# A mixer-preparation stage on one core: the order of the vector and matrix queues is rewritten from head by head to one head ahead

## The chip, the cores and the metric

The kernel runs on one core of a Trainium2 chip. The metric is the device time of one launch in microseconds (us), taken as the median of several executions. The trace that is read below comes from one execution of its own, recorded by the hardware profiler. The engines are named as the profile names them: PE is the matrix engine (TensorE), PEld its weight loads, DVE the vector engine, ACT the scalar engine, POOL GpSimd, SP the engine that issues most transfers.

## The reference, cut to what matters

The reference is two transformer-like blocks in a row over 512 tokens of width 2048. The second block has a gated delta mixer with 8 heads of width 128 over 768 tokens (256 of context and 512 of the sequence), worked in 12 chunks of 64 tokens and in both directions. Before the recurrence, each head needs, per chunk:

```python
g = jnp.cumsum(g, axis=-1)
decay = jnp.exp(jnp.where(tril, g[..., :, None] - g[..., None, :], -jnp.inf))
kb = k * beta[..., None]
lmat = jnp.where(strict, jnp.einsum('bhncd,bhnsd->bhncs', kb, k) * decay, 0.0)
attn = jnp.where(tril, jnp.einsum('bhncd,bhnsd->bhncs', q, k) * decay, 0.0)
k_tail = k * jnp.exp(g_last[..., None] - g)[..., None]
q_head = q * jnp.exp(g)[..., None]
```

with q and k normalised first. The triangular systems built from `lmat` and the other operands are written to device memory and used by later stages.

## The kernel before, in words

The program is a row of stages with a barrier of all engines after each. The stage that the change touches is `delta_prep` (tiles named `gprep_...`), which handles the 8 heads of the delta mixer one after another. It begins after the second input projection and ends before the preparation of the other mixer (tiles `rprep_...`). Nothing of it overlaps another stage.

Each engine has a queue written out by hand in `delta_prep`; semaphores tie the queues together. Per head i the pieces are:

- PE `broadcast(i, d)`: the cumulative gates of direction d are spread over 128 partitions into the PSUM tile `ps_c`. There is one `ps_c`, so each broadcast waits until ACT has read the one before it (`eg_out`).
- DVE `differences(i, d)`: three operations that read `ps_c` and write `em`, `tail` and `total`. ACT `from_start(i, d)` then takes the exponential of `ps_c` into `eg`.
- PE `scales(i)`: the inverse norms of q and k are spread into the PSUM tile `ps_b`. It waits for `n_ok` of head i-1, that is for the end of `weights(i-1)`, which reads `ps_b` last.
- DVE `scale_keys(i)`: waits for `norms` (the end of `scales(i)`) and writes the normalised keys and queries `kq`, two operations.
- PE `products(i)`: the products of keys with keys and queries, 24 matmuls into `ps_b`, after `kq_ok`.
- PE `turn_values(i)`: 24 matmuls that transpose the values into `ps_t`, after `k_out` of head i-1. ACT `values_out(i)` copies them out.
- PE `turn_keys(i)`: the same for the keys, into the same `ps_t`, after `v_out(i)`. DVE `tails(i)` reads it, writes the last part of the output tile `ob` and releases `k_out`.
- DVE `hold(i)`: masks `em`. ACT `exponentials(i)` follows it, after the store of head i-2 has landed.
- DVE `heads(i, d)`: `kq` times `eg`, one operation of 1536 columns for each direction.
- DVE `weights(i)`: six operations that end in `nb`, reading the products from `ps_b`, and then `n_ok`.
- SP `store(i)`: after `k_out`, `ob` goes to `g_scr` and `nb` to `systems`. SP `load(i)`: the inputs, three heads ahead.

DVE operations go through a helper, so most of them stand at line L2323 of the profile, and each waits for the one before it (`dchain`). The head tiles `kq`, `em`, `eg`, `tail`, `total`, `nb` and `ob` have two buffers, `x` has three, and `ps_t`, `ps_b` and `ps_c` one.

In the kernel before, DVE runs `differences(i, 0)`, `tails(i-1)`, `scale_keys(i)`, `heads(i, 0)`, `differences(i, 1)`, `hold(i)`, `heads(i, 1)`, `weights(i)`. PE runs `broadcast(i, 0)`, `turn_keys(i-1)`, `scales(i)`, `broadcast(i, 1)`, `products(i)`, `turn_values(i)`.

Of the kernel before, what the change touches and what calls it, by code (L numbers as in the profile page):

```python
# [21 lines left out]
P = 128  # L22
# [20 lines left out]
C = 64  # L43
NCH = TA // C
NCC = TC // C
GH, GD = 8, 128
# [2233 lines left out]
G_CH, G_TOK = 2 * C + 1, C + 2 * GD + 1  # L2280
# [4 lines left out]
class DeltaPrep:  # L2285
# [158 lines left out]
        self.tt(self.kq[:, u, 0:T // C, 1, :], self.chunks(self.x[:, i % 3, 0, 0:T]), self.chunks(self.ps_b[:, 0:T]))  # L2444
        dve.sem_inc(self.s["kq_ok"], 1)

    def heads(self, dve, i, d):

        u = i % 2
        if i >= 2 and d == 0:  # L2450

            dve.wait_ge(self.stored[u], 48 * (i // 2))
        dve.wait_ge(self.s["eg_out"], 2 * i + d + 1)
        self.tt(self.ob[:, u, :, G_CH * d:G_CH * d + 2 * C].rearrange("p c (j t) -> p c j t", t=C), self.kq[:, u],
                self.eg[:, u, d].unsqueeze(2).to_broadcast([P, NCH, 2, C]))

    def weights(self, dve, i):
        u, em = i % 2, self.em[:, i % 2]
# [59 lines left out]
def delta_prep(nc, k, p2, norms, gates_scr, g_scr, systems):  # L2518


    with Stage(nc, "gprep") as st:
        m = DeltaPrep(nc, st, k, p2, norms, gates_scr, g_scr, systems)
        with nc.Block() as block:
            @block.sync
            def _(sp):
                for i in range(3):
                    m.load(sp, i)
                for i in range(GH):
                    if i + 3 < GH:
                        m.load(sp, i + 3)  # L2530
                    m.store(sp, i)
                m.finish(sp)

            @block.tensor
            def _(pe):
                m.turn_gates(pe)
                for i in range(GH):
                    m.broadcast(pe, i, 0)
                    if i > 0:
                        m.turn_keys(pe, i - 1)  # L2540
                    m.scales(pe, i)
                    m.broadcast(pe, i, 1)
                    m.products(pe, i)
                    m.turn_values(pe, i)
                m.turn_keys(pe, GH - 1)

            @block.scalar
            def _(act_e):
                m.start_act(act_e)
                for i in range(GH):  # L2550
                    m.from_start(act_e, i, 0)
                    m.from_start(act_e, i, 1)
                    m.exponentials(act_e, i)
                    m.values_out(act_e, i)

            @block.vector
            def _(dve):
                m.start(dve)
                for i in range(GH):
                    m.differences(dve, i, 0)  # L2560
                    if i == 0:
                        m.select(dve)
                    else:
                        m.tails(dve, i - 1)
                    m.scale_keys(dve, i)
                    m.heads(dve, i, 0)
                    m.differences(dve, i, 1)
                    m.hold(dve, i)
                    m.heads(dve, i, 1)
                    m.weights(dve, i)  # L2570
                m.tails(dve, GH - 1)


HC = C // 2
# [829 lines left out]
class HeadOutputs:  # L3404
# [53 lines left out]
    def select(self, dve):  # L3458

        nc, link, ident = self.nc, self.g.link, self.k.ident  # L3460
        link(nc.vector.tensor_copy(self.sel[0], ident[0:GH, 0:GH].unsqueeze(2).to_broadcast([GH, GH, P])))
        heads = self.sel[1].rearrange("p t (h n) -> p (t h) n", n=RD)
        link(nc.vector.tensor_copy(heads, ident[0:RH, 0:RH].unsqueeze(2).to_broadcast([RH, RH, RD])))
        dve.sem_inc(self.s["ready"], 1)
# [374 lines left out]
```

## Time and profile before

| | |
|---|---|
| median of 3 executions | 4095.8 us (4090.21 to 4097.6) |
| time of the profiled execution | 4095.8 us |
| its span, first to last instruction | 4094.1 us |
| mean granted PE clock | 0.923 |
| PE busy | 3566.2 us (87%) |
| DVE busy | 2123.4 us (52%) |
| stretch of the trace in which the stage lies | 2660 to 2825 us |

The profiled execution's time is 1.7 us longer than its span, and equals the median. Start times in the trace are counted from the start of the span. A row of the timeline can stand for several instructions in a row; its second number then spans them. "Granted clock" is a share of full speed: 1.00 is 2.4 GHz, 0.50 is 1.2 GHz, and a value between is a mean over both.

### The profile page before, as it was taken

Reading aid. Unit: us, or ns where it says so; the run is one execution under the profiler, and the core shown is the slowest. Engines: PE = TensorE matmul, PEld = TensorE weight load, DVE = VectorE, ACT = ScalarE, POOL = GpSimd, SP = SyncE. Lnnn points to the kernel's source line nnn. Section 1 sums busy time; section 2 is a strip of 40 time slices with the busy share of each in tenths; the row PEclk is TensorE's granted clock in tenths of the full one; section 3 lists DMA queues with packets and bytes.
Section 4 is the critical chain, followed back from the end, with each engine's and each line's share of the span. In section 5 each row is a group of like instructions: output and inputs, shape, how many; then the busy total and the mean of one; then the engine's idle time right before and its main releaser. Section 6 shows DMA issues by size and latency. Waiting matters only on the chain. (4 is left out here: it accounts for less than half of the span.)

```text
span 4094.1 us, 63954 instructions
## 1 busy us (share of the span) xinstructions
PE 3566.2 (87%) x28192; PEld 2840.0 (69%) x28192; DVE 2123.4 (52%) x2296; ACT 676.6 (17%) x1103; POOL 788.0 (19%) x819
## 2 busy tenths in 40 slices
PE   6999999999998989799999999985566446878898
PEld 3777777777887878688888888763455435777476
DVE  2577777733335555554543542285788544311464
ACT  2122222312000001211110100022233101221100
POOL 0111111111000000061024062002757665000000
PEclk8999999999999999899999999987788768788799
DMA  9444444444233453222222233276467698665143
GB/s 390 151 150 148 161 145 144 156 178 160 102 125 122 164 196 109 103 85 85 99 97 85 93 114 116 88 246 217 129 200 208 186 217 195 159 198 171 54 170 108
DMA packets 290470, 616.56 MB, mean 151 GB/s; under 512 B 117497, under 2 KB 184177, under 8 KB 258449
## 3 DMA queue, kind: packets, MB, share of 16 engines
q1 hardware_dynamic: 186736, 427.49, 31.7%
q0 software_dynamic: 21936, 95.56, 7.2%
q10 hardware_dynamic: 81520, 89.42, 6.6%
q8 instruction: 222, 3.64, 0.4%
q14 instruction: 56, 0.45, 0.0%
HBM read 472.02 MB, written 140.39 MB: 150 GB/s over the span
## 5 line engine op out<-in xcount | busy, mean ns | idle before, releaser
L180 PE MATMUL front_ps<-b_hT,p_wb 128*128 128x512 f32 x4224 | 979.2, 392 | 6.8 <-PEq L94 6.8
L180 PEld LDWEIGHTS front_ps<-b_hT,p_wb 128*128 128x128 f32 x4224 | 789.9, 188 | 187.3 <-issue 20.6
L1770 PE MATMUL in_ps<-b_hT,in_wb 128*128 128x512 f32 (+1 forms) x3264 | 750.8, 391 | 13.3 <-DVE in_wb L1757 13.3
L1770 PEld LDWEIGHTS in_ps<-b_hT,in_wb 128*128 128x128 f32 (+1 forms) x3264 | 607.1, 187 | 148.1 <-DVE in_wb L1757 13.5
L1755 DVE CAST in_wb<-in_raw 128x2048 fp32r<-128x2048 f32 (+1 forms) x68 | 82.6, 1215 | 536.4 <-PE in_ps L1770 531.5
L168 DVE CAST p_wb<-p_raw 128x2048 fp32r<-128x2048 f32 x88 | 108.0, 1227 | 430.3 <-PE front_ps L180 419.0
L811 POOL DMA_DIRECT2D front_mwb<-in_w_ada x128 | 101.4, 797 | 794.3 <-PE front_mps L821 789.4
L1770 PEld LDWEIGHTS in_ps<-b_hc,in_wb 128*128 128x128 f32 (+1 forms) x1728 | 211.4, 189 | 3.2
L1770 PE MATMUL in_ps<-b_hc,in_wb 128*128 128x256 f32 (+1 forms) x1728 | 212.6, 283 | 0.0
L170 DVE TENSOR_TENSOR p_wb<-p_raw,p_wb 128x2048 fp32r<-128x2048 f32 x88 | 201.8, 2293 | 3.0
L1209 PE MATMUL mid_ps<-mid_wb,b_hT 128*128 128x512 f32 x768 | 178.3, 393 | 13.7 <-DVE mid_wb L1194 13.7
L1079 PE MATMUL merge_ps<-b_hT,merge_wb 128*128 128x512 f32 x768 | 178.5, 395 | 12.5 <-DVE merge_wb L1067 10.1
L1209 PE MATMUL last_ps<-last_wb,last_pair 128*128 128x512 f32 x768 | 177.2, 393 | 11.3 <-DVE last_wb L1194 11.3
L478 DVE SCALAR_TENSOR_TENSOR bf_both<-front_up,front_taps,bf_both 128x512 f32<-128x512 f32 x240 | 180.4, 752 | 11.8
L1079 PEld LDWEIGHTS merge_ps<-b_hT,merge_wb 128*128 128x128 f32 x768 | 146.2, 191 | 44.8 <-DVE merge_wb L1067 10.5
L1209 PEld LDWEIGHTS last_ps<-last_wb,last_pair 128*128 128x128 f32 x768 | 146.2, 190 | 43.5 <-issue 12.9
L1757 DVE TENSOR_TENSOR in_wb<-in_raw,in_wb 128x2048 fp32r<-128x2048 f32 (+1 forms) x68 | 173.9, 2557 | 2.3
L1209 PEld LDWEIGHTS mid_ps<-mid_wb,b_hT 128*128 128x128 f32 x768 | 144.6, 189 | 43.9 <-issue 14.1
L2005 POOL TENSOR_TENSOR in_mdx<-in_mx 128x255 f32<-128x255 f32 (+9 forms) x53 | 59.1, 1114 | 526.7 <-ACT in_mx L1982 524.5
L2604 POOL TENSOR_TENSOR rprep_sn<-rprep_sn 96x62 f32<-96x62 f32 (+15 forms) x124 | 140.0, 1129 | 9.7
L2602 POOL TENSOR_TENSOR rprep_sn<-rprep_sn 96x62 f32<-96x62 f32 (+15 forms) x124 | 132.5, 1068 | 9.7
L1788 POOL MEMSET in_gper_row<- 128x2 f32 x1 | 0.1, 100 | 679.3 <-POOLq L94 679.3
(446 smaller groups left out, 4756.9 us busy)
## 6 DMA issues: line engine op xcount, KB each, us to landing
p_raw<-in_w_in_tiles SPq DMA_DIRECT2D x88, 1024.0 KB, 6.1
in_raw<-in_w_in_tiles SPq DMA_DIRECT2D x67, 1024.0 KB, 4.8
front_mwb<-in_w_ada POOLq DMA_DIRECT2D x128, 512.0 KB, 5.0
r_scr<-rprep_ob ACTq DMA_DIRECT2D x16, 2694.0 KB, 14.1
scan_rops<-r_scr SPq DMA_DIRECT2D x24, 1796.0 KB, 11.3
open_wb<-in_w_ada_groups SPq DMA_DIRECT2D x32, 1024.0 KB, 11.2
g_scr<-gprep_ob SPq DMA_DIRECT2D x8, 3474.0 KB, 11.4
merge_raw<-in_w_branch_units SPq DMA_DIRECT2D x32, 512.0 KB, 4.6
```

What stands on the lines that cost most here:

```text
L168: nc.vector.tensor_copy(self.wb[:, n % 2, 0], self.raw[:, n % 2]).then_inc(self.high_ok, 1)
L170: nc.vector.tensor_tensor(self.wb[:, n % 2, 1], self.raw[:, n % 2], self.wb[:, n % 2, 0].bitcast(F32), ALU.subtract).then_inc(self.w_split, 1)
L180: last = self.nc.tensor.matmul(self.ps[:, n % 2, :], self.wb[:, n % 2, x, kt, :], self.hT[:, y, kt, :], start=kt == term == 0, stop=kt == ...
L478: link(nc.vector.scalar_tensor_tensor(acc, u[:, j:j + T], self.taps[:, i, j:j + 1], acc, ALU.mult, ALU.add))
L811: pool.dma_start(self.wb[:, m % 2], w[m % 4, :, :, c:c + self.COLS]).then_inc(self.w_in[m % 2], 16)
L1079: last = self.nc.tensor.matmul(self.ps[:, u, :], self.wb[:, u, x, kt, :], self.pair[:, y, j, kt, :], start=kt == n == 0, stop=kt == self.C ...
L1209: last = self.nc.tensor.matmul(self.bank(i), self.pair[:, x, q * self.KQ + kt, t * P:(t + 1) * P], self.wb[:, n % 2, y, kt, :], start=q == ...
L1755: nc.vector.tensor_copy(high, raw).then_inc(self.high_ok, 1)
L1757: nc.vector.tensor_tensor(low, raw, high.bitcast(F32), ALU.subtract).then_inc(self.w_split, 1)
L1770: last = self.nc.tensor.matmul(self.ps[0:width, n % 3, first:end], self.wb[:, n % 2, x, kt, 0:width], h[:, y, kt, :], start=kt == term == ...
L2602: link(ops.tensor_tensor(t, y[:, :, a, j:j + 1].to_broadcast([BATCH, 2, na, ni]), y[:, :, j:j + 1, after].to_broadcast([BATCH, 2, na, ni]) ...
L2604: link(ops.tensor_tensor(y[:, :, a, after], y[:, :, a, after], t, ALU.subtract))
```

## The change

The queues of the stage are reordered. DVE computes `differences` (and `hold`) of head i+1 between the other operations of head i, and does `tails(i)` right after `weights(i)`. The two `heads` operations of a head are issued together, behind one wait for both exponentials. PE does `products(i)` and `turn_keys(i)` first, and then `broadcast(i+1, 1)`, `scales(i+1)`, `turn_values(i+1)` and `broadcast(i+2, 0)`. ACT keeps its order (its loop is only written otherwise), and SP's queue is untouched. No operation is added, removed or resized.

```diff
-    def heads(self, dve, i, d):
+    def heads(self, dve, i):
         u = i % 2
-        if i >= 2 and d == 0:
+        if i >= 2:
             dve.wait_ge(self.stored[u], 48 * (i // 2))
-        dve.wait_ge(self.s["eg_out"], 2 * i + d + 1)
-        self.tt(self.ob[:, u, :, G_CH * d:G_CH * d + 2 * C].rearrange("p c (j t) -> p c j t", t=C), self.kq[:, u],
-                self.eg[:, u, d].unsqueeze(2).to_broadcast([P, NCH, 2, C]))
+        dve.wait_ge(self.s["eg_out"], 2 * i + 2)
+        for d in range(2):
+            self.tt(self.ob[:, u, :, G_CH * d:G_CH * d + 2 * C].rearrange("p c (j t) -> p c j t", t=C), self.kq[:, u],
+                    self.eg[:, u, d].unsqueeze(2).to_broadcast([P, NCH, 2, C]))
...
                 m.turn_gates(pe)
-                for i in range(GH):
-                    m.broadcast(pe, i, 0)
-                    if i > 0:
-                        m.turn_keys(pe, i - 1)
-                    m.scales(pe, i)
-                    m.broadcast(pe, i, 1)
-                    m.products(pe, i)
-                    m.turn_values(pe, i)
-                m.turn_keys(pe, GH - 1)
+                m.broadcast(pe, 0, 0)
+                for i in range(-1, GH):
+                    if i >= 0:
+                        m.products(pe, i)
+                        m.turn_keys(pe, i)
+                    if i + 1 < GH:
+                        m.broadcast(pe, i + 1, 1)
+                        m.scales(pe, i + 1)
+                        m.turn_values(pe, i + 1)
+                    if i + 2 < GH:
+                        m.broadcast(pe, i + 2, 0)
...
                 m.start(dve)
-                for i in range(GH):
-                    m.differences(dve, i, 0)
-                    if i == 0:
+                for i in range(-1, GH):
+                    if i >= 0:
+                        m.scale_keys(dve, i)
+                    if i + 1 < GH:
+                        m.differences(dve, i + 1, 0)
+                    if i < 0:
                         m.select(dve)
-                    else:
-                        m.tails(dve, i - 1)
-                    m.scale_keys(dve, i)
-                    m.heads(dve, i, 0)
-                    m.differences(dve, i, 1)
-                    m.hold(dve, i)
-                    m.heads(dve, i, 1)
-                    m.weights(dve, i)
-                m.tails(dve, GH - 1)
+                    if i >= 0:
+                        m.heads(dve, i)
+                    if i + 1 < GH:
+                        m.differences(dve, i + 1, 1)
+                        m.hold(dve, i + 1)
+                    if i >= 0:
+                        m.weights(dve, i)
+                        m.tails(dve, i)
```

## Rows read from the trace of the kernel before

**Rows 1.** Page: busy time, share of the span and instructions of each engine.

```profile
PE 3566.2 (87%) x28192; PEld 2840.0 (69%) x28192; DVE 2123.4 (52%) x2296; ACT 676.6 (17%) x1103; POOL 788.0 (19%) x819
```

**Rows 2.** Busy time by stretch; after the engines: granted clock, DMA share, GB/s.

```profile
2660.00:2825.00 165.00, 127.33 (x1312) 91.62 (x1312) 127.39 (x152) 36.37 (x49) 0.00 (x0) 0.84 0.72 246
2691.00:2809.00 118.00, 103.71 (x1104) 75.41 (x1102) 107.98 (x126) 30.70 (x42) 0.00 (x0) 0.91 0.79 272
```

**Rows 3.** Timeline of DVE: start, duration, line, operation, count, idle before.

```profile
2670.04 0.95 DVE L2323 TENSOR_TENSOR gprep_em<-gprep_ps_c,gprep_gb 64x768 f32<-64x768 f32 x1 [2.11 <-PE gprep_ps_c L2374]
...
2689.86 0.96 DVE L2323 TENSOR_TENSOR gprep_nb<-gprep_ps_b,gprep_em 128x768 f32<-128x768 f32 x1
...
2707.77 0.95 DVE L2323 TENSOR_TENSOR gprep_em<-gprep_ps_c,gprep_gb 64x768 f32<-64x768 f32 x1
...
2709.26 1.76 DVE L2323 TENSOR_TENSOR gprep_ob<-gprep_ps_t,gprep_tail 128x1536 f32<-128x1536 f32 x1
2711.24 1.67 DVE L2323 TENSOR_TENSOR gprep_kq<-gprep_x,gprep_ps_b 128x768 f32<-128x768 f32 x2 [0.22 <-DVE gprep_ob L2323]
...
2716.45 0.96 DVE L2323 TENSOR_TENSOR gprep_em<-gprep_em,all_gmask 128x768 f32<-128x768 f32 x1
2717.56 1.76 DVE L2323 TENSOR_TENSOR gprep_ob<-gprep_kq,gprep_eg 128x1536 f32<-128x1536 f32 x1
...
2723.54 0.96 DVE L2323 TENSOR_TENSOR gprep_nb<-gprep_ps_b,gprep_em 128x768 f32<-128x768 f32 x1
2724.64 0.95 DVE L2323 TENSOR_TENSOR gprep_em<-gprep_ps_c,gprep_gb 64x768 f32<-64x768 f32 x1
...
2807.91 0.96 DVE L2323 TENSOR_TENSOR gprep_nb<-gprep_ps_b,gprep_em 128x768 f32<-128x768 f32 x1
```

**Rows 4.** Timeline of PE in the stage, heads 0 and 2 and head 3's scales.

```profile
2672.86 2.07 PE L2384 MATMUL gprep_ps_b<-gprep_inv,gprep_n_sel 32*128 32x512 f32 x2 [2.86 <-DVEq L2353]
...
2677.42 2.08 PE L2373 MATMUL gprep_ps_c<-gprep_gT,gprep_g_sel 128*128 128x512 f32 x2
...
2680.28 3.74 PE L2394 MATMUL gprep_ps_b<-gprep_kq 128*64 128x128 f32 x48
...
2707.73 1.12 PE L2384 MATMUL gprep_ps_b<-gprep_inv,gprep_n_sel 32*128 32x512 f32 x2 [1.22 <-DVEq L2470]
...
2713.46 4.21 PE L2394 MATMUL gprep_ps_b<-gprep_kq 128*64 128x128 f32 x48
2717.51 2.79 PE L2416 MATMUL gprep_ps_t<-all_ident,gprep_x 128*64 128x128 f32 x48
2720.22 1.13 PE L2373 MATMUL gprep_ps_c<-gprep_gT,gprep_g_sel 128*128 128x512 f32 x2
2721.18 0.59 PE L2374 MATMUL gprep_ps_c<-gprep_gT,gprep_g_sel 128*128 128x256 f32 x2
2721.90 2.84 PE L2403 MATMUL gprep_ps_t<-all_ident,gprep_kq 128*64 128x128 f32 x48
2724.67 1.12 PE L2384 MATMUL gprep_ps_b<-gprep_inv,gprep_n_sel 32*128 32x512 f32 x2
...
2726.49 0.59 PE L2386 MATMUL gprep_ps_b<-gprep_inv,gprep_n_sel 32*128 32x256 f32 x2
```

**Rows 5.** Busy time and granted clock (0.50) of a short stretch.

```profile
2674.00:2677.00 3.00, 3.00 (x6) 1.21 (x4) 0.00 (x0) 0.00 (x0) 0.00 (x0) 0.50 0.02 5
```

**Rows 6.** Timeline of ACT: an exponential of the gates, and the copy of the values.

```profile
2671.48 0.81 ACT L2484 ACTIVATE gprep_eg<-gprep_ps_c 128x768 f32<-128x768 f32 x1 [9.18 <-DVEq L2431]
...
2720.34 1.46 ACT L2500 ACTIVATE gprep_ob<-gprep_ps_t 128x1536 f32<-128x1536 f32 x1 [1.47 <-PE gprep_ps_t L2416]
```

**Rows 7.** Timeline of SP: the last transfers of the stage.

```profile
2811.27 6.51 SPq L2510 DMA_DIRECT2D systems<-gprep_nb  x2
```

**Rows 8.** Transfers of the stage: KB each, median us to landing.

```profile
g_scr<-gprep_ob SPq DMA_DIRECT2D x8, 3474.0 KB, 11.4
systems<-gprep_nb SPq DMA_DIRECT2D x16, 192.0 KB, 11.7
```

More of the change, by code:

```diff
@@ L2549, in _ @@
                 m.start_act(act_e)
-                for i in range(GH):
[L2551 to L2554, printed above, removed]
+                for i in range(-1, GH):
+                    if i + 1 < GH:
+                        m.from_start(act_e, i + 1, 0)
+                        m.from_start(act_e, i + 1, 1)
+                        m.exponentials(act_e, i + 1)
+                        m.values_out(act_e, i + 1)
             @block.vector
@@ L2558, in _ @@
                 m.start(dve)
-                for i in range(GH):
-                    m.differences(dve, i, 0)
-                    if i == 0:
-                        m.select(dve)
-                    else:
-                        m.tails(dve, i - 1)
-                    m.scale_keys(dve, i)
-                    m.heads(dve, i, 0)
-                    m.differences(dve, i, 1)
-                    m.hold(dve, i)
-                    m.heads(dve, i, 1)
-                    m.weights(dve, i)
-                m.tails(dve, GH - 1)
+                for i in range(-1, GH):
+                    if i >= 0:
[3 more added lines that the diff above has]
+                    if i < 0:
+                        m.select(dve)
+                    if i >= 0:
+                        m.heads(dve, i)
+                    if i + 1 < GH:
+                        m.differences(dve, i + 1, 1)
[3 more added lines that the diff above has]
+                        m.tails(dve, i)
 HC = C // 2
```

## The prediction

> **What bounds the kernel now.** I read the page first, for what the kernel as a whole waits for: PE is busy 87% of the span and DVE 52% [rows 1]. That does not decide this case, because the change touches one stage between two barriers. So I asked for busy time in that stage's stretch alone: 165 us, or 4% of the span. Over its regular part, 118 us, DVE is busy 107.98 us and PE 103.71 us [rows 2], so neither engine has much room. The timeline of DVE shows which one sets the pace. Head 2 starts at 2707.77 and head 3 at 2724.64, a period of 16.87 us, and between them the operations stand end to end, with 0.22 us as the longest gap [rows 3]. The 10.0 us that DVE is not busy in those 118 are such gaps. DVE bounds the stage, and PE's work lies beside it: PE is let go by DVE (`scales` at 2707.73, after the last `nb` operation) and is done before DVE needs it. The question is whether this stays so in the new order.
>
> **What the change removes and adds.** No operation is added. One wait less stands before the second `heads`; the gaps around waits are 0.11 to 0.22 us [rows 3], so this is worth at most 0.2 us a head, and nothing if DVE waits elsewhere. What matters is where PE's pieces stand between the points at which DVE needs them. I follow one period, from the end of `nb` of head i-1 (time 0) to the end of `nb` of head i.
>
> The durations, start to next start. On DVE [rows 3]: `differences` 1.49 us (2707.77 to 2709.26), `tails` 1.98, `scale_keys` 1.67, one `heads` operation 1.76 and so 3.55 for the pair, `hold` 1.11, `weights` 5.18 (2719.32 to 2724.50). On PE [rows 4], `scales` takes 4.56 us in head 0 (2672.86 to 2677.42), where the granted clock was 0.50 [rows 5], and 2.41 in head 3 (2724.67 to 2727.08). 24 turning or product matmuls take 4.05 in head 2's `products` and 2.71 to 2.77 in the turns after it (the same 48 passes, half clock against full clock). A broadcast takes 2.86 (2677.42 to 2680.28) and 1.55 (2720.22 to 2721.77) in the same two states.
>
> Which clock applies? In head 2, PE idled 1.22 us before `scales`; its first pair of passes took 1.12 us, and by the products at 2713.46 each pass was half as fast as the full-clock turns at 2717.51 [rows 4]. In the new order (below) PE idles nearly 8 us before every `scales`, so I take `scales` and the 24 matmuls behind it at 1.2 GHz, and the rest at 2.4 GHz, as the return came after 4.05 us of dense passes in head 2 and inside the 3.74 us of head 0's products.
>
> The period, in PE's new order:
> - 0.15: `n_ok` reaches PE. `scales(i)` 4.56, to 4.7. DVE has done `tails(i-1)` by 2.1, and waits **2.7 us** for `norms`. In the kernel before, `differences` and `tails` (3.5 us) covered this.
> - `scale_keys(i)` ends at 6.5. DVE wants `differences(i+1, 0)` next, which needs `broadcast(i+1, 0)`. That one is queued behind `turn_values(i)`: 4.7 + 4.05 + 1.55 = 10.3. DVE waits **3.8 us**.
> - DVE then does `differences(i+1, 0)` and `heads(i)`, to about 15.4. PE does `products(i)` 2.77, `turn_keys(i)` 2.77 and `broadcast(i+1, 1)` 1.55, to 17.4. DVE waits **2.1 us**. ACT is not late in this: `values_out(i)`, 1.46 us, ends at 10.3, before `turn_keys` wants `ps_t`, and the exponential of the gates starts 1.44 us after `differences` starts and takes 0.81 [rows 3, 6], so `eg_out` comes at 12.6 and PE wants it at 15.8.
> - DVE does `differences(i+1, 1)`, `hold(i+1)` and `weights(i)`: 0.1 + 1.49 + 1.11 + 5.18, to 25.3.
>
> So the period is 0.15 + 4.56 + 4.05 + 1.55 + 2.77 + 2.77 + 1.55 + 0.1 + 7.78 = **25.3 us** against 16.87. It holds all of PE's work in series with 7.8 us of DVE's work, and PE idles that long: the condition for the low clock at the next `scales`. With everything at full clock it is 25.3 - 2.15 - 1.34 = 21.8.
>
> The start. `differences(0, 0)` is at 2670.04 as before; ACT frees `ps_c` at 2672.3 [rows 3, 6]. Then, at the low clock, `broadcast(0, 1)` with 0.1 for its wait, `scales(0)` and `turn_values(0)` (2.96 + 4.56 + 4.05, to 2683.9), `broadcast(1, 0)`, `products(0)`, `turn_keys(0)`, `broadcast(1, 1)` (8.64, to 2692.5) and DVE's 7.9 end head 0 at 2700.4. Before, it ended at 2690.82. Six periods of 25.3 lead to 2852.2. The last head has no `differences` to do: 0.15 + 4.56 + 0.15 + 1.67 + 0.2 + 3.55 + 5.18 = 15.5 (the products are there at 11.5, when its third operation wants them). End of the last `nb`: 2867.7, against 2808.87 [rows 3]. That is **+58.8 us**.
>
> The transfers. After the last `nb`, both kernels do `tails` and one store; this end stays. In between, a store is issued in about 7 us [rows 7] and lands 11.7 us after its last issue at most by the median [rows 8], so at 2.1 + 6.9 + 11.7 = 20.7 of the period; the ACT `exponentials` that wait for it can start at 20.1, and their result is wanted a period later. Cost nothing; without that cover 0.6 us a head, 4 us. SP's queue carries less per us than now.
>
> The profiled execution took 4095.8 us, equal to the median, so the sum is 4095.8 + 58.8 = 4154.6; I say 4154.
>
> **A rule against a row.** With the granted clock at 0.50, PE was busy all of 2674 to 2677 with `scales` [rows 5]: busy alone did not raise it there. The Trainium skill (TensorE: Matmul & The Clock Gate, What's actually happening) says that the default state is throttled and that activity releases it. Read as PE's busy time, 4.56 us of `scales` would release it before `turn_values`. I follow the row.
>
> **The rivals.**
> - *The clock is back before the value turns.* The mechanism is that of the skill's sentence; the price is 1.34 us in six periods and in the start, 9.4 us: 4145. Against it: the row just named. Chance 0.12.
> - *The full clock throughout the periods.* If the idle stretch doesn't lower it, the period is 21.8 and the last head 13.3: 2700.4 + 130.8 + 13.3 = 2844.5, +35.6, so 4131. For it: heads with `scales` at full speed exist (2724.67). Against it: there PE had no gap before. Chance 0.13.
> - *The clock returns later.* The broadcast behind the value turns is slow too, 1.31 us seven times: 4164; with the products as well, up to 4173. Chance 0.07.
> - *Only the start is lost.* If PE's pieces were ready in time after all, the start costs 9.6 us, less the 3.6 us that the last head saves (16.87 against 13.3): 4102. This needs `scales`, value turns and broadcast (6.7 us at full clock) to fit into `tails` and `scale_keys` (3.65 us). Chance 0.05.
> - *Faster.* The mechanism is the look-ahead itself: DVE never waits, and the wide gaps around waits, three of 0.1 to 0.2 us a head, go, while work of the next head fills DVE at the start; at most the 10.0 us of gaps [rows 2] go: 4086 to 4092. It decides from the same point, PE's 6.7 us within 3.65 us. I see nothing that gives it. Chance 0.03.
>
> **How the numbers follow.** The forecast has 0.60. All cases with low clock anywhere, 0.79, lie between 4145 and 4173; its own range is 4144 to 4166. The full-clock case at 4131 must be inside for 8 in 10, so the range goes from 4130 to 4167. A difference of 0.2% (8.2 us) is about what a measurement of this kernel can tell from none. Faster 0.03, same 0.05, slower 0.92.
>
> **What would show it.** In the changed kernel's trace: the distance from one `nb` to the next, 25 us; three waits of DVE a head, for `scales` (before `kq`), and for a broadcast before each `em` from `ps_c`, of 2.7, 3.8 and 2.1 us; PE idle nearly 8 us before each `scales`, whose three pairs then take 4.6 us, and value turns of about 4.1 us; later stages as before, only shifted. The prediction is wrong if DVE does not wait for the broadcasts, if `scales` runs at 2.4 us in most heads (then 4131), or if a store holds ACT.

## The result, and the profile after

The changed kernel took 4167.8 us (median of 3, 4160.57 to 4168.13) against 4095.8 us: the ratio is 1.0172, 95% interval 1.0155 to 1.0188. It is slower, as forecast; the forecast was 4154, and the measured median lies 0.8 us above the upper end of the range, 4167. Its profiled execution has a span of 4164.7 us, 70.6 more than before.

First the page of the changed kernel: busy time by engine.

```profile
span 4164.7 us, 63954 instructions
...
PE 3582.6 (86%) x28192; PEld 2855.1 (69%) x28192; DVE 2122.5 (51%) x2296; ACT 676.5 (16%) x1103; POOL 788.5 (19%) x819
```

The instruction counts are those of [rows 1]. DVE does the same work in the same time; PE is busy 16.4 us longer at the same 28192 matmuls. So something is slower on PE, and the rest of the 70.6 us is waiting.

Next, the changed stage by stretches. The first row is all of it; the others follow one period, behind the end of head 0's `weights`. The columns are those of [rows 2].

```profile
2663.00:2888.00 225.00, 146.25 (x1312) 106.28 (x1312) 127.29 (x151) 36.32 (x49) 0.00 (x0) 0.74 0.52 181
2703.60:2708.10 4.50, 4.48 (x6) 1.83 (x6) 1.76 (x1) 0.00 (x0) 0.00 (x0) 0.50 0.38 142
2708.20:2712.10 3.90, 3.90 (x49) 3.81 (x48) 1.64 (x2) 0.00 (x0) 0.00 (x0) 0.67 1.02 391
2712.20:2720.50 8.30, 8.30 (x106) 6.56 (x104) 4.81 (x5) 2.27 (x2) 0.00 (x0) 1.00 1.00 318
2720.70:2728.50 7.80, 0.00 (x0) 0.00 (x0) 7.23 (x10) 2.11 (x4) 0.00 (x0) 0.74 0.02 7
2728.60:2733.10 4.50, 4.49 (x6) 1.82 (x6) 1.76 (x1) 0.00 (x0) 0.00 (x0) 0.50 0.38 147
2733.20:2738.20 5.00, 5.00 (x49) 4.93 (x48) 1.64 (x2) 0.00 (x0) 0.00 (x0) 0.51 1.03 384
```

The stage's stretch is 225 us against 165, with DVE busy 127.29 us as before (127.39 in [rows 2]). The period has two halves: from 2703.60 to 2720.5 PE is busy all the time, and from 2720.70 to 2728.50 it does nothing while DVE is busy 7.23 of 7.80 us. Before, both were busy side by side. Behind the idle stretch the granted clock is 0.50 in `scales`.

The same period on DVE: start, duration, operation, idle before and what ended it.

```profile
2703.66 1.76 DVE L2323 TENSOR_TENSOR gprep_ob<-gprep_ps_t,gprep_tail 128x1536 f32<-128x1536 f32 x1
2708.37 1.68 DVE L2323 TENSOR_TENSOR gprep_kq<-gprep_x,gprep_ps_b 128x768 f32<-128x768 f32 x2 [2.95 <-PE gprep_ps_b L2386]
2713.78 0.95 DVE L2323 TENSOR_TENSOR gprep_em<-gprep_ps_c,gprep_gb 64x768 f32<-64x768 f32 x1 [3.74 <-PE gprep_ps_c L2374]
...
2715.28 3.56 DVE L2323 TENSOR_TENSOR gprep_ob<-gprep_kq,gprep_eg 128x1536 f32<-128x1536 f32 x2
2720.74 0.96 DVE L2323 TENSOR_TENSOR gprep_em<-gprep_ps_c,gprep_gb 64x768 f32<-64x768 f32 x1 [1.90 <-PE gprep_ps_c L2374]
...
2727.55 0.96 DVE L2323 TENSOR_TENSOR gprep_nb<-gprep_ps_b,gprep_em 128x768 f32<-128x768 f32 x1
```

These are the three waits of the prediction, in its order: 2.95, 3.74 and 1.90 us (forecast 2.7, 3.8 and 2.1). None of them is in [rows 3]. The waits of six periods together say the same, with who waited, for whom, us in total, times and longest:

```profile
PE gprep_ps_b L2384 <- DVEq L2471: 48.2, 6, 8.3
DVE gprep_em L2323 <- PE gprep_ps_c L2374: 37.0, 12, 4.9
DVE gprep_kq L2323 <- PE gprep_ps_b L2386: 17.7, 6, 3.0
```

DVE waits (37.0 + 17.7) / 6 = 9.1 us a head for PE, and PE waits 8.0 us a head for DVE.

And PE, from head 1's `scales` on:

```profile
2703.62 2.07 PE L2384 MATMUL gprep_ps_b<-gprep_inv,gprep_n_sel 32*128 32x512 f32 x2 [8.26 <-DVEq L2471]
...
2708.18 4.07 PE L2416 MATMUL gprep_ps_t<-all_ident,gprep_x 128*64 128x128 f32 x48
2712.18 1.13 PE L2373 MATMUL gprep_ps_c<-gprep_gT,gprep_g_sel 128*128 128x512 f32 x2
...
2719.06 1.12 PE L2373 MATMUL gprep_ps_c<-gprep_gT,gprep_g_sel 128*128 128x512 f32 x2
...
2733.17 5.20 PE L2416 MATMUL gprep_ps_t<-all_ident,gprep_x 128*64 128x128 f32 x48
```

`scales` takes 4.56 us (2703.62 to 2708.18), as in head 0 of before [rows 4]. The value turns take 4.07 us in one head and 5.20 in the next, and so on in turn.

From the last row of one `weights` to the next, the periods are 25.0, 26.1, 25.0, 26.2, 25.1, 26.1 and, for the last head, 15.5 us. From the first `differences` to the end of the last `nb`, the stage takes 200.6 us against 138.8: 61.8 more, where 58.8 was forecast. The first `differences` begins 1.8 us later than before, in stages ahead of the change, and the remaining 7.0 us come behind the stage; more on these below.

A second trace of the changed kernel, unchanged, has a shorter stage: 197.0 us. PE there, in head 0, and the stretch in which the clock is up:

```profile
2678.34 2.84 PE L2416 MATMUL gprep_ps_t<-all_ident,gprep_x 128*64 128x128 f32 x48
```

```profile
2677.00:2680.00 3.00, 3.00 (x35) 2.18 (x35) 2.56 (x5) 2.11 (x4) 0.00 (x0) 1.00 0.00 0
```

In the first trace the granted clock was still 0.50 there and head 0's value turns took 5.3 us. From the first `differences` to the end of head 0 it is 27.2 us in the second trace and 31.7 in the first; the mean period is 25.55 and 25.58. So the periods repeat, and the start does not.

### The profile page after: what moved, and what is told of

It is laid out like the page before. It is cut to its first block and busy times, and to the rows that moved or that the text cites. A ratio compares the mean times of both kernels' runs of the same rounds, so it can differ in the third digit from the quotient of the medians.

```text
span 4164.7 us, 63954 instructions
## 1 busy us (share of the span) xinstructions
PE 3582.6 (86%) x28192; PEld 2855.1 (69%) x28192; DVE 2122.5 (51%) x2296; ACT 676.5 (16%) x1103; POOL 788.5 (19%) x819
```

## Experiments

Five variants of the changed kernel, three of the kernel before, one delay of it, and three unchanged repeats. Periods are the mean over the first six, from `nb` to `nb`, in each run's own trace; ratios are against the kernel before, run on the same chip. There it took 4104.0, 4102.2 and 4101.6 us (medians of the three groups of runs), 6 to 8 us more than 4095.8, so the ratios are what compares.

**1. The longest wait taken away.** PE's broadcast for the next `differences` stands ahead of the value turns.

```diff
                         m.scales(pe, i + 1)
-                        m.turn_values(pe, i + 1)
                     if i + 2 < GH:
                         m.broadcast(pe, i + 2, 0)
+                    if i + 1 < GH:
+                        m.turn_values(pe, i + 1)
```

> The changed kernel with one swap in PE's queue: broadcast(i+2, 0) stands before turn_values(i+1), so DVE's longest wait (3.8 to 4.9 us a head, before differences(i+1, 0)) shrinks to about 1.2 us. Theory 'series': all of PE's pieces lie in one chain from the end of weights to the second broadcast, and the swap leaves their sum as it is; the wait moves to differences(i+1, 1), and the period stays 25.6 us or grows by 1.3 (the broadcast falls into the low clock): 4167 to 4178 us. Rival 'each wait costs its own length': 3 us a head go, the period is 22.5 and the time about 4147.

Measured: 4164.1 us, ratio 1.0146 (1.0126 to 1.0167), an interval that overlaps the changed kernel's but, at its lower end, would reach the rival's 4147 too (1.0126 x 4095.8 = 4147). The trace decides: the period is 25.51 us, where the rival wanted 22.5. DVE in that kernel, one period:

```profile
2727.90 1.68 DVE L2323 TENSOR_TENSOR gprep_kq<-gprep_x,gprep_ps_b 128x768 f32<-128x768 f32 x2 [2.95 <-PE gprep_ps_b L2386]
2730.66 0.95 DVE L2323 TENSOR_TENSOR gprep_em<-gprep_ps_c,gprep_gb 64x768 f32<-64x768 f32 x1 [1.09 <-PE gprep_ps_c L2374]
...
2740.24 0.96 DVE L2323 TENSOR_TENSOR gprep_em<-gprep_ps_c,gprep_gb 64x768 f32<-64x768 f32 x1 [4.44 <-PE gprep_ps_c L2374]
```

This is a short period (25.0 us), as the one shown for the changed kernel. The wait of 3.74 us is now 1.09, and the one of 1.90 is now 4.44: 5.64 and 5.53 in sum. The rival, that each wait costs its own length, falls. The 1.3 us that I had allowed for a slow broadcast didn't appear either: the broadcast was slow (2.9 us, 2727.71 to 2730.56), but PE spends the low-clock stretch in it, and the value turns behind it took 2.8 to 4.0 us where they had taken 4.0 to 5.2.

**2. The shortest wait taken away.** PE's second broadcast stands ahead of `turn_keys`, so that something leaves the chain.

```diff
                         m.products(pe, i)
-                        m.turn_keys(pe, i)
                     if i + 1 < GH:
                         m.broadcast(pe, i + 1, 1)
+                    if i >= 0:
+                        m.turn_keys(pe, i)
+                    if i + 1 < GH:
                         m.scales(pe, i + 1)
```

> The changed kernel with another swap in PE's queue: broadcast(i+1, 1) stands before turn_keys(i), so the 2.77 us of turn_keys leave the chain and run while DVE does hold and weights. This takes away DVE's shortest wait (1.9 us). Theory 'series': PE is done with broadcast(i+1, 1) at 15.2 us of the period and DVE's heads at 16.0, so the period falls from 25.6 to 23.8, and the time by 7 x 1.8 = 13 us to about 4155. Rival 'the clock is what costs, the order little': within 4 us of the changed kernel, since scales and the value turns stay at the low clock.

Measured: 4152.2 us, ratio 1.0126 (1.0108 to 1.0145); period 23.96. PE in that kernel, `scales` and the value turns of head 1:

```profile
2699.37 2.07 PE L2384 MATMUL gprep_ps_b<-gprep_inv,gprep_n_sel 32*128 32x512 f32 x2 [6.22 <-DVEq L2471]
...
2703.92 4.96 PE L2416 MATMUL gprep_ps_t<-all_ident,gprep_x 128*64 128x128 f32 x48
```

`scales` was as slow as in the changed kernel, and the period fell by 1.6 us where 1.8 was expected. This wait was half as long as the one of experiment 1 and worth more, since 2.77 us of PE work went under DVE's `weights` with it.

**3. Both turns behind the broadcasts**, with DVE's new order kept.

```diff
                         m.products(pe, i)
-                        m.turn_keys(pe, i)
                     if i + 1 < GH:
                         m.broadcast(pe, i + 1, 1)
+                    if i >= 0:
+                        m.turn_values(pe, i)
+                        m.turn_keys(pe, i)
+                    if i + 1 < GH:
                         m.scales(pe, i + 1)
-                        m.turn_values(pe, i + 1)
...
                         m.from_start(act_e, i + 1, 1)
+                    if i >= 0:
+                        m.values_out(act_e, i)
+                    if i + 1 < GH:
                         m.exponentials(act_e, i + 1)
-                        m.values_out(act_e, i + 1)
```

> The changed kernel with both turns behind the broadcasts: PE does products(i), broadcast(i+1, 1), turn_values(i), turn_keys(i), scales(i+1), broadcast(i+2, 0), and ACT's values_out moves accordingly. DVE's order stays that of the change. Theory 'PE's order is the cause, DVE's look-ahead is innocent': only scales and one broadcast are left ahead of DVE, PE is busy while DVE does weights, the clock stays up for most of it, the period is 17.3 to 18.5 us and the time 4105 to 4120. With the clock low it is 21.6 and 4140. Rival 'doing differences a head ahead costs in itself': above 4145.

Measured: 4114.6 us, ratio 1.0033 (1.0020 to 1.0045); period 18.51 us (17.6 to 19.4). Of the 8.7 us that the change added to a period, 7.1 are gone with DVE's look-ahead in place. DVE's new order is therefore not what costs most; PE's is. PE in that kernel:

```profile
2726.31 2.84 PE L2403 MATMUL gprep_ps_t<-all_ident,gprep_kq 128*64 128x128 f32 x48 [1.67 <-ACTq L2503]
2730.24 1.12 PE L2384 MATMUL gprep_ps_b<-gprep_inv,gprep_n_sel 32*128 32x512 f32 x2 [1.09 <-DVEq L2471]
2731.20 1.40 PE L2385 MATMUL gprep_ps_b<-gprep_inv,gprep_n_sel 32*128 32x512 f32 x2
```

PE works on the turns while DVE is in `weights`, has only 1.09 us idle ahead of `scales`, and begins that at full clock. In every second head, this one among them, the clock falls within `scales` (1.40 us for its second pair, where 1.02 is the full-clock time), and the products behind it take 3.9 us; those are the periods of 19.4. How much of the remaining 1.6 us is clock and how much order was not measured.

**4. The clock by itself.** 44 extra matmuls a head keep PE busy in most of its idle stretch; the next broadcast overwrites their result.

```diff
+    def filler(self, pe, i, n):
+        pe.wait_ge(self.s["eg_out"], 2 * i + 4)
+        for c in range(n):
+            h = 64 * (c % 2)
+            self.nc.tensor.matmul(self.ps_c[h:h + 64, 0:GD], self.kq[:, i % 2, 0, 0, :], self.k.ident[:],
+                                  start=True, stop=True)
...
                         m.broadcast(pe, i + 1, 1)
+                        if i >= 0:
+                            m.filler(pe, i, 44)
                         m.scales(pe, i + 1)
```

> The changed kernel with 44 extra turning matmuls per head on PE, into ps_c, after ACT has read it and before scales: they fill some 5.2 of the 8 us in which PE idles, and their result is overwritten. Order and waits stay those of the changed kernel. Theory 'the low clock is 3.5 to 4 us of each period': scales takes 2.4 us and the value turns 2.7, the period is 21.8 to 22.2 instead of 25.6, the time 4141 to 4145. Rival 'the clock falls anyway or costs nothing': 4165 to 4170, or slower if the filler is still running when n_ok comes.

Measured: 4140.4 us, ratio 1.0093 (1.0071 to 1.0115); period 22.10. PE in that kernel:

```profile
2718.91 6.69 PE L2411 MATMUL gprep_ps_c<-all_ident,gprep_kq 128*64 128x128 f32 x88 [2.49 <-ACTq L2493]
2725.53 1.12 PE L2384 MATMUL gprep_ps_b<-gprep_inv,gprep_n_sel 32*128 32x512 f32 x2
...
2727.87 2.84 PE L2423 MATMUL gprep_ps_t<-all_ident,gprep_x 128*64 128x128 f32 x48
...
2741.57 5.03 PE L2411 MATMUL gprep_ps_c<-all_ident,gprep_kq 128*64 128x128 f32 x88 [2.49 <-ACTq L2493]
2747.07 1.12 PE L2384 MATMUL gprep_ps_b<-gprep_inv,gprep_n_sel 32*128 32x512 f32 x2 [0.48 <-DVEq L2478]
```

`scales` takes 2.34 us (2725.53 to 2727.87) and the value turns 2.8. More work on PE made the kernel shorter. The filler has a cost of its own, though: in every second head it takes 6.69 us and not 5.03, since the clock had fallen before it, and holds `scales` back by 1.1 us. Those periods are 22.66 us long, the others 21.54, where PE waits for DVE again. So of the 8.7 us of a period, the clock is some 4.0 (25.58 less 21.54) and the order, with all passes at full clock, some 4.7 (21.54 less 16.86).

**5. PE's order without DVE's.** The changed kernel with DVE's queue and split `heads` as before.

```diff
-                for i in range(-1, GH):
-                    if i >= 0:
-                        m.scale_keys(dve, i)
...
+                for i in range(GH):
+                    m.differences(dve, i, 0)
...
+                        m.tails(dve, i - 1)
+                    m.scale_keys(dve, i)
+                    m.heads(dve, i, 0)
+                    m.differences(dve, i, 1)
```

> PE's new order alone: DVE keeps the queue of the kernel before, with split heads. Theory: broadcast(i+1, 1) now stands before scales(i+1) and waits for the exponential behind differences(i+1, 0), and the products stand behind a broadcast that waits for differences(i+1, 1). Worked out from the same durations the period is 20.6 us at full clock and 23.4 with scales at the low clock, so 4096 + 7 x 3.7 to 7 x 6.5, that is 4122 to 4142 us. Rival 'DVE's look-ahead is what costs': within 8 us of the kernel before.

Measured: 4149.9 us, ratio 1.0111 (1.0093 to 1.0129); period 23.49, as worked out for the low clock (23.4); the time is 8 us above the range that I had made of it, and by the ratio, on the 4095.8 from which that range was made, 4141 and inside. DVE's waits for `scales` and the products there:

```profile
DVE gprep_kq L2323 <- PE gprep_ps_b L2386: 33.9, 6, 6.7
DVE gprep_ob L2323 <- PE gprep_ps_b L2394: 7.4, 6, 1.2
```

With experiment 3 this settles the halves: DVE's new order with a fitting PE order is 1.6 us a period above the kernel before, PE's new order with DVE's old one 6.6.

**6. Joined heads alone**, in the kernel before.

```diff
-                    m.heads(dve, i, 0)
                     m.differences(dve, i, 1)
                     m.hold(dve, i)
-                    m.heads(dve, i, 1)
+                    m.heads(dve, i)
```

> The kernel before with only the two heads operations joined behind one wait (differences(i, 1) and hold(i) move ahead of the first). Theory 'DVE stays full': one wait less, 0.1 to 0.2 us a head, and in heads where the broadcast runs at the low clock it may come up to 1.2 us late: a period of 16.7 to 17.4 us, the time within 5 us of the kernel before. Rival 'the joined wait is part of the loss': a period above 18 and the time above 4105.

Measured: 4106.0 us, ratio 1.0013 (0.9996 to 1.0029): not told apart from no change. The periods are 16.87 to 17.2 us with one of 18.5; the wait saved does not show.

**7. and 8. Relieving DVE in the kernel before.** These test what the whole argument began with, that DVE bounds the stage. `tails` moves to ACT, and SP waits for both engines before a store; in run 7, `heads(i-1, 1)` takes its place.

```diff
+    def tails(self, act_e, i):
+        u = i % 2
+        act_e.wait_ge(self.s["tok_k"], i + 1)
+        for c in range(NCH):
+            last = self.nc.scalar.activation(self.ob[:, u, c, 2 * G_CH + C + GD:2 * G_CH + C + 2 * GD], self.ps_t[:, c * GD:(c + 1) * GD],
+                                             ACT.Copy, scale=self.tail[:, u, c:c + 1])
+        self.alink(last)
+        act_e.sem_inc(self.s["k_out"], 1)
...
                     else:
-                        m.tails(dve, i - 1)
+                        m.heads(dve, i - 1, 1)
...
                     m.hold(dve, i)
-                    m.heads(dve, i, 1)
```

> The kernel before with DVE relieved: tails goes to ACT as 12 operations of 128 columns per head, and heads(i-1, 1) moves into its place, so that scales stays covered. Theory 'DVE bounds the stage before': the period falls by the 1.98 us of tails to 14.9, or to 15.5 where PE (13.9 us of work at full clock) and the transfers press, the time by 11 to 16 us against the kernel before. Rival 'the stage is as much bound by PE or by the transfers': period within 0.5 us of 16.87, no difference.

Measured for run 7: 4099.0 us, ratio 0.9994 (0.9984 to 1.0003): no difference told. The period fell to 16.4, by 0.4 us and not by 2, which is what the rival had said. The trace gives another reason than the rival's: a wait took the place of the work:

```profile
2720.01 0.96 DVE L2323 TENSOR_TENSOR gprep_em<-gprep_em,all_gmask 128x768 f32<-128x768 f32 x1 [1.28 <-ACTq L2500]
```

The `heads` operation that I had moved had covered ACT's exponentials. Run 8 puts another one there, and lets ACT report the first of its exponentials by itself.

```diff
                     m.scale_keys(dve, i)
-                    m.heads(dve, i, 0)
                     m.differences(dve, i, 1)
                     m.hold(dve, i)
+                    m.heads(dve, i, 0)
                     m.weights(dve, i)
...
         self.alink(self.nc.scalar.activation(self.em[:, u], self.em[:, u], ACT.Exp))
+        act_e.sem_inc(self.s["em_out"], 1)
...
-        act_e.sem_inc(self.s["em_out"], 1)
```

> The run before this one of the same kind (tails on ACT) reached a period of 16.33 us, and DVE waited 1.28 us in each for ACT's three exponentials, which nothing covered any more. Here heads(i, 0) stands between hold and weights again, and ACT reports the first exponential by itself. Theory 'DVE bounds the stage': that wait goes, the period is 15.0 to 15.5, or a little longer where the second broadcast runs at the low clock, the time 10 to 15 us below the kernel before. Rival 'PE or the transfers hold it': the period stays at 16.3 and no difference is measured.

Measured for run 8: 4088.2 us, ratio 0.9966 (0.9953 to 0.9979). It is faster than both kernels. Every period is 15.07 or 15.08 us. DVE and PE over seven of them, and ACT's `tails`:

```profile
2691.00:2796.00 105.00, 94.22 (x1114) 71.15 (x1112) 95.28 (x119) 53.17 (x126) 0.00 (x0) 1.00 0.87 299
```

```profile
2723.26 3.21 ACT L2478 ACTIVATE gprep_ob<-gprep_ps_t,gprep_tail 128x128 f32<-128x128 f32 x12
```

ACT spends 3.21 us where DVE spent 1.76, and the period is 1.8 us shorter all the same. The granted clock is 1.00 throughout; it was 0.91 in the same part of the kernel before [rows 2].

**9. to 12. The stages behind.** Three unchanged repeats, and a delay.

> The kernel before, unchanged, for a second trace of it. In the trace of before, the next stage (the preparation of the other mixer, up to the last operation of its solver) took 438.3 us; in the changed kernel and the four variants so far it took 446.2 to 449.5. Theory 'that stage varies by itself': it takes 444 us or more here too at the same code. Rival 'the change makes the next stage longer': 436 to 440 again.

> The changed kernel, unchanged, for a second trace. The next stage took 438.3, 444.4, 441.4 and 441.3 us in the traces with PE's old order in the changed stage, and 446.2 to 449.5 in the six with a new one. Theory 'the next stage really is longer behind PE's new order': 446 to 450 again. Rival 'it varies by itself': anywhere from 438 to 450.

> The kernel before, a third trace on the same chip as the one above. Theory 'longer only behind the new order': the next stage takes 438 to 445 us. Rival 'it varies by itself': it can as well take 447 or more.

> The kernel before with DVE repeating its first two copies 40 times more at the start of the stage, some 57 us in which PE idles; all orders as before. The next stage starts as late as in the changed kernel. Theory 'what counts for the next stage is when it starts': it takes 446 to 450 us. Rival 'it is PE's order, or chance': 438 to 445. The time is 4096 plus 57 us either way, plus 7 by the first theory.

```diff
-        for d in range(2):
+        for d in [0, 1] * 41:
             link(nc.vector.tensor_copy(self.g_sel
...
```

The next stage took 438.3, 444.4 and 446.3 us in the three traces of the kernel before, 449.5 and 446.2 in the two of the changed one, and 450.1 behind the delay with PE's old order. The executions took 4095.0 and 4095.5 us (before), 4163.3 (changed) and 4158.1 (delay). From the start of the next stage to the end of the span it is 1269.2, 1267.7 and 1270.5 us in the kernel before, 1276.2 and 1277.8 in the changed one, and 1277.4 behind the delay. The third trace of the kernel before, with 446.3 us in the next stage, lies within what the changed kernel has there, so that stage varies by itself. PE's new order isn't needed for a longer rest either: the delayed kernel has the old order and shows the same 7 to 8 us, in one trace. Whether a later start does it is open. Against that stand run 8, whose next stage starts 11 us earlier, at 1277.6, and experiments 4 and 5, which start it 40 and 49 us later, at 1272.1 and 1272.0. What is shown is that the same code took between 1266 and 1283 us over all fourteen traces. What is firm is the stage's own part: 197.0 and 200.6 us in the changed kernel against 137.6 to 138.8 in three traces of the kernel before, 58 to 63 us. The one execution of the changed kernel in the third group is 61.7 us above the median of the kernel before there (4163.3 against 4101.6), which leaves little for the later stages.

## Why the prediction was right, and where not

- *DVE bounds the stage before.* Shown. Over the 118 us of regular heads all waits of DVE that the profile lists for the kernel before are of DVE for itself, 0.2 us at most, and none is for PE or ACT (whom it waited for, us in total, times, longest):

```profile
DVE gprep_kq L2323 <- DVE gprep_ob L2323: 1.6, 7, 0.2
DVE gprep_ob L2323 <- DVE gprep_kq L2323: 1.3, 6, 0.2
```

  Run 8 agrees: with 1.98 us of work taken from DVE and its waits covered, the period fell by 1.8 us, though ACT had more to do. By itself it would not decide this, as the clock rose with it and PE's work became shorter too.
- *The three waits, and one chain in series.* Shown. The waits stand in the trace at 2.95, 3.74 and 1.90 us. Experiment 1 shows that they are one chain and not three costs; experiments 2 and 3 show that the time comes back when PE's work leaves the chain.
- *One wait less before heads is worth nothing.* Not told apart from zero (experiment 6).
- *The clock falls in the idle stretch.* Shown: 0.50 in `scales` in both heads whose stretch is listed, 4.56 us for it in all seven heads that follow an idle stretch, and some 4.0 us of each period (experiment 4), where the prediction's 25.3 - 21.8 gives 3.5. The rival of full clock throughout gave a period of 21.8; with the filler it was 21.54 where the filler held nothing up.
- *The rule on activity.* The Trainium skill (TensorE: Matmul & The Clock Gate, What's actually happening) says that activity releases the throttle. PE was busy 4.49 of 4.50 us in `scales`, and in head 2 the clock was still 0.51 over the next 5 us of turns; these took as long in every second head. In the other heads the clock came back inside the value turns (0.67 over 2708.20 to 2712.10). Read as PE's busy time, the rule would have had the value turns at full clock in every head; the trace does not agree, and the 4145 of that rival was not reached.
- *The 24 matmuls behind scales, 4.05 us.* This term was too small. I took head 2's products of before as a low-clock duration, though 4.05 is only 1.5 times the 2.71 us of full clock. Split in two, that stretch of the kernel before reads:

```profile
2713.50:2715.50 2.00, 2.00 (x21) 2.00 (x22) 1.97 (x2) 0.00 (x0) 0.00 (x0) 0.50 1.02 378
2715.50:2717.50 2.00, 2.00 (x32) 2.00 (x30) 1.70 (x4) 0.81 (x1) 0.00 (x0) 0.80 1.03 395
```

  The clock rose within it, so that 4.05 us was a mixture. The value turns took 4.0 and 5.1 us in turn, and 5.3 in head 0 (2681.62 to 2686.93): 1.3 us more at the start and 0.3 us in the mean period, which is the 3.0 us between 58.8 and 61.8.
- *The start at the low clock.* It came so in the profiled execution (31.7 us to the end of head 0 where 30.4 was forecast), and not in the second trace (27.2). That this stage is 58.2 us longer than the 138.8, next to the forecast 58.8, is luck: 3.2 us less at the start, 1.5 more in the six periods and 1.1 more in the last head.
- *Later stages as before, only shifted.* This failed: 7.0 us in the profiled pair. With 3.0 from the turns and 1.8 from ahead of the stage it makes 70.6 of the forecast 58.8. The 4095.8 to which the sum was added was also low for this kernel: 47 later executions, on three chips, have medians of 4101.6 to 4104.0, and against those the changed kernel's 4160.6 to 4169.6 is some 57 to 68 us more. A stage that differs by some us from trace to trace at the same code should have widened the upper end, and the range was too narrow there.
- *The store.* In no period of the changed kernel does a transfer end a wait of ACT or DVE. In experiment 3, where the period was 18.5 us, ACT waited for `systems` 6.5 us in four heads, and DVE did not wait for ACT.

## What to carry to other kernels

When two engines hand work to each other, write down for each wait what stands ahead of its releaser in that engine's queue: a piece that nobody wants yet (here the turns) belongs behind the pieces that are wanted, and under the other engine's longest stretch. The sum of the chain decides, not the longest wait: removing 2.65 us of a wait gave nothing, and removing one of 1.90 us gave 1.6. Before work is taken from the bounding engine, look at what that work covers; run 7 lost 1.3 of its 2 us to a wait that had been hidden. And a second trace of the same kernel tells which parts of a stage repeat, here the periods, and which depend on the execution, here the first head.

## What the runs showed of the hardware

The low clock outlasts busy time. Over the 4.5 us of `scales` (6 records, PE busy 4.49) and the 5.0 us of value turns behind it (49 records), the granted clock was 0.50 and 0.51. With an idle stretch filled with matmuls whose result nobody reads, the clock was up at its end: `scales` then took 2.34 us and not 4.56, and the kernel became 0.8% shorter than the changed one by the ratios (1.0093 against 1.0172). The same 48 passes of turning matmuls took 2.8 us at full clock and 5.2 where nearly all ran at half; a duration between these is a mixture, and its stretch has to be split before it serves as a price.
